# A state-space layer's prologue on one core: responses in column groups, norm sums per step, merged scans, tables built kind by kind

**Trace summary.** One profiled execution on the slowest core, in us unless ns is written; L12 is line 12 of the kernel. 1 busy time (PEld: TensorE's weight loads), 2 busy tenths in 40 slices (PEclk: granted clock), 3 DMA queues, 4 the chain that ended last, 5 costly groups with the idle time before them and its releaser, 6 DMA issues.

```text
span 1222.1 us, 25292 instructions
## 1 busy us (share of the span) xinstructions
PE 1144.1 (94%) x9672; PEld 1123.6 (92%) x9672; DVE 733.3 (60%) x1252; ACT 457.8 (37%) x754; POOL 412.4 (34%) x831
## 2 busy tenths in 40 slices
PE   4999769999999999987988779999999999999998
PEld 4998659999999999987988668999999999999998
DVE  6867865687873377754335752445777623677731
ACT  5425673444441144424431123334444411444420
POOL 6016768777867677771020650000000000000000
PEclk9998899999999999998975689999999999999999
DMA  7322003233353232317553231222322322322322
GB/s 241 130 87 80 27 27 99 101 120 112 106 195 121 100 117 104 113 58 267 141 129 119 72 109 60 88 100 70 103 86 90 108 95 71 102 86 87 112 90 105
DMA packets 51130, 129.06 MB, mean 106 GB/s; under 512 B 16897, under 2 KB 20209, under 8 KB 51073
## 3 DMA queue, kind: packets, MB, share of 16 engines
q1 hardware_dynamic: 46880, 115.54, 28.8%
q0 software_dynamic: 4192, 12.77, 2.8%
HBM read 109.79 MB, written 18.21 MB: 105 GB/s over the span
## 4 chain that ended last, share of the span: by engine, by line
PE 54%; POOL 27%; DMA 9%; issue 5%; DVE 4%; ACT 1%; SPq 0%; DVEq 0%; ACTq 0%
PE ps L1408 16%; PE ps L1410 16%; PE ps L1409 16%; POOL ptmp L483 5%; POOL rec L484 4%; POOL rec L487 4%; POOL ptmp L485 4%; POOL ptmp L486 4%; POOL ptmp L482 4%; DMA c_scr<-rec 3%; DMA g_scr<-rec 2%; DMA e_scr<-rec 2%; PE ps L1643 2%; PE ps L1687 1%; PE ps L1648 1%
## 5 line engine op out<-in xcount | busy, mean ns | idle before, releaser
L1408 PE MATMUL ps<-hx_hi,w_hi 128*128 128x260 f32 x1600 | 455.1, 284 | 18.5 <-DVE w_lo L907 12.1
L1410 PE MATMUL ps<-hx_hi,w_lo 128*128 128x260 f32 x1600 | 452.6, 283 | 0.0
L1409 PE MATMUL ps<-hx_lo,w_hi 128*128 128x260 f32 x1600 | 451.3, 282 | 0.0
L619 ACT ACTIVATE w_hi<-w_raw 128x1024 fp32r<-128x1024 f32 (+1 forms) x156 | 175.8, 1127 | 501.5 <-PE ps L1410 478.5
L1408 PEld LDWEIGHTS ps<-hx_hi,w_hi 128*128 128x128 f32 x1600 | 301.7, 189 | 21.3 <-DVE w_lo L907 12.7
L1410 PEld LDWEIGHTS ps<-hx_hi,w_lo 128*128 128x128 f32 x1600 | 301.6, 188 | 0.0
L1409 PEld LDWEIGHTS ps<-hx_lo,w_hi 128*128 128x128 f32 x1600 | 301.4, 188 | 0.1
L907 DVE TENSOR_TENSOR w_lo<-w_raw,w_hi 128x1024 fp32r<-128x1024 f32 (+1 forms) x156 | 209.6, 1344 | 115.7 <-ACT w_hi L619 115.4
L1408 PE MATMUL ps<-hid_hi,w_hi 128*128 128x260 f32 x704 | 200.3, 284 | 12.2 <-DVE w_lo L907 12.2
L1409 PE MATMUL ps<-hid_lo,w_hi 128*128 128x260 f32 x704 | 199.8, 284 | 0.0
L1410 PE MATMUL ps<-hid_hi,w_lo 128*128 128x260 f32 x704 | 199.8, 284 | 0.0
(11 more groups left out here) (257 smaller groups left out, 1683.2 us busy)
## 6 DMA issues: line engine op xcount, KB each, us to landing
w_raw<-in_wup SPq DMA_DIRECT2D x88, 512.0 KB, 3.2
w_raw<-in_wdn SPq DMA_DIRECT2D x32, 704.0 KB, 4.1
w_raw<-in_wglu SPq DMA_DIRECT2D x16, 512.0 KB, 3.2
w_raw<-in_wqkv SPq DMA_DIRECT2D x12, 512.0 KB, 3.3
w_raw<-in_wo SPq DMA_DIRECT2D x8, 512.0 KB, 3.5
g_scr<-rec POOLq DMA_DIRECT2D x8, 512.0 KB, 3.2
c_scr<-rec POOLq DMA_DIRECT2D x8, 512.0 KB, 3.1
wst<-g_scr SPq DMA_DIRECT2D x8, 512.0 KB, 7.5
```

The lines of the kernel that those rows point to most:

```text
L619: act.activation(w_hi[b][:, 0:kt * P], w_raw[b][:, 0:kt * P], ACT.Copy).then_inc(hi_done, 1)
L1408: pe.matmul(out, wh, xh, start=(k == 0), stop=False)
L1409: pe.matmul(out, wh, xl, start=False, stop=False)
L1410: ins = pe.matmul(out, wl, xh, start=False, stop=(k == kt - 1))
```

**Old kernel.**

| | us |
|---|---|
| median of 3 runs (lowest to highest) | 1223.31 (1222.53 to 1225.32) |
| the profiled execution's own time | 1223.88 |
| its span, first to last instruction | 1222.1 |
| PE busy in the span | 1144.1 |
| DVE, ACT, POOL busy | 733.3, 457.8, 412.4 |
| mean granted TensorE clock, as a share of full | 0.955 |

**Reference program.**

```python
def s5_mixer(h, st_re, st_im, a_re, a_im, log_dt, b_re, b_im, c_re, c_im, d_skip, w_glu):
    n, l, _ = h.shape
    ab_re, ab_im, bb_re, bb_im = s5_discretize(a_re, a_im, log_dt, b_re, b_im)
    u = h.astype(F32).reshape(n, l, N_SSM_GROUPS, SSM_GROUP)
    bu_re = jnp.einsum('nlgc,gpc->nlgp', u, bb_re)
    bu_im = jnp.einsum('nlgc,gpc->nlgp', u, bb_im)
    ...
    _, _, xr, xi = lax.associative_scan(complex_affine_combine, (a_r, a_i, bu_re, bu_im), axis=1)
    y = (jnp.einsum('nlgp,gcp->nlgc', xr, c_re.astype(F32))
         - jnp.einsum('nlgp,gcp->nlgc', xi, c_im.astype(F32)))
    y = y.reshape(n, l, D_MODEL) + d_skip.astype(F32) * h.astype(F32)
    z = jax.nn.gelu(y).astype(h.dtype)
    zz = z @ w_glu
    out = zz[..., :D_MODEL] * jax.nn.sigmoid(zz[..., D_MODEL:])
```

**Change tried.** Two places of the program: the DMA queue ahead of `dn01`, and everything from `dn01`'s tiles to the first `glu` unit.

- Tables are built kind by kind: all g, then all c, then all e. In `cmul` POOL no longer waits after the first and the fourth product. Each kind has its own semaphore, and the e tables alternate between two halves of `rec`. SP no longer waits for the tables ahead of the first `dn01` tiles.
- In `dn01`, ACT and DVE do a tile's norm work and `hg` first and split the next weights after it; `hg` comes ahead of the square. SP stores `hg` ahead of the next weight load.
- The ten gathers of a tile are shared: five on SP's queue, three and the two small ones on POOL's queue.
- The norm is computed per step on PE (`step_stat`): selection matrices put each step's sum on the right partitions, so that ACT and DVE handle 80 columns and no longer 520.
- Responses are turned round: `ccd` (32 columns) is stationary and the g table (128 columns) moves, and the four pairs of a part write four groups of 32 PSUM partitions, which means four column groups of PE. Four transposes for each half (`turn_responses`) bring them into the layout of before.
- DVE scales four tiles of `u_in`, POOL the other four. `states_in` of parts 0 and 1 stand between and behind the responses, and the Toeplitz matmuls no longer wait for `x_done`.
- Eight scans of 64 become two of 256 for each part, with a decay factor per column that is zero where a pair starts (`decays`, on ACT).
- `rots` has five buffers in two pieces each, loaded apart from `recs`.

```diff
-            sp.wait_ge(sem("scr_out"), 16 * 3 * NJ)
...
             load_unit("dn01", 0)
             load_unit("dn01", 1)
-
             sp.wait_ge(units_done, BASE["dn01"] + 2)
+            sp.wait_ge(sem("g_out"), 16 * NJ)
...
             for k in range(KT):
-                if k % 2 == 0:
-                    load_unit(*(("dn01", 2 + k // 2) if k < 4 else ("glu", k // 2 - 2)))
                 sp.wait_ge(sem("h_done"), k + 1)
                 sp.dma_start(h_scr[k * P:(k + 1) * P, :], tiles(hg, k)).then_inc(sem(f"h_out{k % 2}"), 16)
+                if k < 6:
+                    load_tile(*(("dn01", 2 + k // 2) if k < 4 else ("glu", 0)), k % 2)
                 if k >= 1:
                     u_tile(k - 1)
...
+                tt(t0, a_re, b_re, ALU.mult)
+                after(tt(t1, a_im, b_im, ALU.mult))
+                after(tt(o_re, t0, t1, ALU.add if conj else ALU.subtract))
...
             pool.wait_ge(units_done, BASE["glu"] + 2)
             for h in range(2):
                 pool.memset(toep[:, h * CH * 512:(h + 1) * CH * 512], 0.0).then_inc(sem("toep_zeroed"), 1)
-                for j in (4 + 2 * h, 5 + 2 * h):
-                    block_diagonals(j)
+                if h == 0:
+                    u_tile(KT - 1)
+                    for j in range(4, NJ):
+                        block_diagonals(j)
...
+            pool.wait_ge(sem("rstd_u_done"), 1)
+            pool.wait_ge(sem("u_in"), 16 * SPG * KT)
+            pool.wait_ge(sem("u_in_late"), 16 * (CH + 2 - SPG) * KT)
+            for k in range(KT // 2, KT):
+                v = u3[:, CH * k:CH * (k + 1), :]
+                pool.tensor_tensor(v, v, rstd_u[:].rearrange("p (o c) -> p o c", o=1).to_broadcast([P, CH, UW]),
+                                   ALU.mult).then_inc(sem("u_ready_late"), 1)
...
                 for ri in range(2):
-                    for q in range(JQ):
-                        at = (ri * JQ + q) * NC
-                        ins = dve.tensor_tensor_scan(
-                            zst[b][:, at:at + NC],
-                            mag8[:, JQ * j + q:JQ * j + q + 1].to_broadcast([P, NC]),
-                            vrot[ri][:, q * NC:(q + 1) * NC], 0.0, ALU.mult, ALU.add)
+                    ins = dve.tensor_tensor_scan(zst[b][:, ri * JQ * NC:(ri + 1) * JQ * NC], decay[b],
+                                                 vrot[ri][:], 0.0, ALU.mult, ALU.add)
...
+            def step_stat():
+                pe.wait_ge(sqs_done, KT * 3)
+                pe.wait_ge(sem("sel_made"), 1)
+                for c0 in (0, NS + NC):
+                    pe.matmul(ps[:, 0, c0:c0 + NS], ones[:], sqs[:, SEQ:TOK], start=True, stop=True)
+                for t in range(CH):
+                    at = (CH - 1 - t) * GC
+                    ins = pe.matmul(ps[:, 0, NS:NS + NC], sel_w[:, at:at + P], by_step(sqs[:, 0:SEQ])[:, t],
+                                    start=(t == 0), stop=(t == CH - 1))
+                ins.then_inc(stat_done, 1)
...
+                for ri in range(2):
+                    for q in range(JQ):
+                        ins = pe.matmul(ps[32 * q:32 * q + 32, 6, (j % 4) * P:(j % 4) * P + P],
+                                        ccd_view(j)[:, q, ri].rearrange("p e c -> p (e c)"), g4[:, q, ri, :],
+                                        start=(ri == 0), stop=(ri == 1), skip_group_check=True)
                 ins.then_inc(sem("resp_done"), 1)
...
+            for j in range(NJ):
+                responses(j)
+                turn_tables(j)
+                if j == 1:
+                    step_stat()
+                if j == 4:
+                    turn_responses(0)
+                if j == BOTH - 1:
+                    states_in(0)
+            states_in(1)
+            turn_responses(1)
```

More of the change, by code:

```diff
@@ L96, in trunk_program @@
         x, _ = place("x", KT * TOK)
-        w_raw, w_hi, w_lo = [], [], []
+        w_raw, w_hi, w_lo, w_end = [], [], [], []
         for b in range(2):
-            w_raw.append(place(f"w_raw{b}", NPAIR * P)[0])
-            w_hi.append(place(f"w_hi{b}", NPAIR * P, F32R)[0])
-            w_lo.append(place(f"w_lo{b}", NPAIR * P, F32R)[0])
+            for group, name, dt in ((w_raw, "w_raw", F32), (w_hi, "w_hi", F32R), (w_lo, "w_lo", F32R)):
+                t, off = place(f"{name}{b}", NPAIR * P, dt)
+                group.append(t)
+                w_end.append(off + 4 * KT * P)
         hx_hi, HX = place("hx_hi", KT * TOK, F32R)
@@ L138, in trunk_program @@
         recs = [place(f"recs{b}", JQ * 2 * P, at=D0 + 32768 + 4096 * b)[0] for b in range(2)]
-        rots = [place(f"rots{b}", 2 * JQ * NC, at=D0 + 40960 + 2048 * b)[0] for b in range(2)]
+        ROTS = 5
+        rots = [[place(f"rot{b}_{r}", JQ * NC, at=D0 + 40960 + 2048 * b + 1024 * r if b < 2 else w_end[2 * b - 4 + r])[0]
+                 for r in range(2)] for b in range(ROTS)]
         wst, _ = place("wst", GP * 2 * P, at=HX)
@@ L390, in _ @@
             sp.wait_ge(units_done, BASE["glu"] + 2)
-            load_step(0)
-            load_step(1)
+            load_unit("glu", 1)
+            sp.wait_ge(sem("c_out"), 16 * NJ)
+            for b in range(2):
+                sp.wait_ge(sem(f"e_out{b}"), 16 * NJ // 2)
+            load_rots(0)
+            load_rots(1)
+            load_recs(0)
             for h in range(2):
@@ L567, in _ @@
                 block_diagonals(j)
+            after(pool.memset(sel_w, 0.0))
+            pool.memset(sel_w[:, 112:112 + GC], 1.0 / D).then_inc(sem("sel_made"), 1)
             pool.wait_ge(hid_ready, 2 * NPAIR)
@@ L655, in body @@
                             norm_sd(0)
-                        if k:
+                        if k and name != "dn01":
                             split(u + 2, b, k)
@@ L660, in body @@
                         work(it, b, u)
-                first = n - 1 if name == "qkv" else 1 if name[:2] == "up" else 0
+                        if k and name == "dn01":
+                            split(u + 2, b, k)
+                first = n - 1 if name in ("qkv", "dn01") else 1 if name[:2] == "up" else 0
                 for it in range(first):
@@ L945, in body @@
                             take(it, b, u)
-                        if k and (not waits_norm or name == "qkv"):
+                        if k and (not waits_norm or name == "qkv") and name != "dn01":
                             split(u + 2, b, k)
@@ new lines, in _ @@
+            for b in range(2):
+                dve.wait_ge(sem(f"e_out{b}"), 16 * NJ // 2)
+            skip(0)
+            for j in range(BOTH):
+                weights_out(j)
+                if j == 2:
+                    dve.wait_ge(sd_done, 3)
+                    dve.reciprocal(rstd_u[:], rstd2).then_inc(rstd_done, 1)
+                    dve.wait_ge(rstd_done, 3)
+                    dve.sem_inc(sem("rstd_u_done"), 1)
+                    dve.memset(decay[0].rearrange("p (q c) -> p q c", q=JQ)[:, :, 0:1], 0.0
+                               ).then_inc(sem("decay_zeroed"), 1)
+                if j == 4:
+                    responses_out(0)
@@ L1625, in _, with tables, turn_tables, responses @@
             stage("dn01", hid_hi, hid_lo, (hid_ready, NPAIR))
-            norm_stat(2)
-            pe.wait_ge(evac, BASE["glu"] + 2)
-            for j in range(NJ):
-                g4 = wst[:, j * 1024:(j + 1) * 1024].rearrange("p (q r n) -> p q r n", q=JQ, r=2)
+            def tables(j):
+                return wst[:, j * 1024:(j + 1) * 1024].rearrange("p (q r n) -> p q r n", q=JQ, r=2)
+            def turn_tables(j):
+                g4 = tables(j)
+                if j == 1:
+                    pe.wait_ge(evac, BASE["glu"] + 2)
+                if j >= 2:
+                    pe.wait_ge(sem("wst_act"), j - 1)
+                    pe.wait_ge(sem("wst_dve"), min(j - 1, BOTH))
+                for q in range(JQ):
+                    for ri in range(2):
+                        m = 2 * q + ri
+                        ins = pe.transpose(ps[:, turn_bank(j) + m // 4, (m % 4) * P:(m % 4) * P + P],
+                                           g4[:, q, ri, :], ident[:])
+                ins.then_inc(sem("g_turned"), 1)
+            def responses(j):
+                g4 = tables(j)
                 if j == 0:
```

338 lines of the change are left out of this document (193 added, 145 removed).

**After the run.** Change in run time: -3.9%.

| | us |
|---|---|
| changed kernel, median of 4 runs (lowest to highest) | 1174.22 (1172.17 to 1175.44) |
| kernel before, median of 4 runs beside it | 1222.92 (1216.60 to 1225.32) |
| ratio, 95% interval | 0.9607 (0.9583 to 0.9631) |
| profiled execution after: own time, span, mean clock | 1173.18, 1171.4, 0.985 |

The change gains 48.7 us on the medians, some 4%. The forecast was 1163 us with a range of 1154 to 1180: direction and range held, the point was 11 us too low. The span fell by 50.7 us (1222.1 to 1171.4), and the first `glu` matmul comes 50.7 us earlier too (744.34 to 693.65 us), so all of the gain and all of the miss lie ahead of `glu`.

A forecast was written before the change was run, and what follows sets the result against it. From 544 to 744.5 us it saw three limits: a held-back load, a half-clock PE stream and a DMA queue in the loop. Gains of 14.9 + 26.5 + 19.1 = 60.5 off 1223.9 gave 1163 us, range 1154 to 1180.

The forecast's parts named there:

- Term 1: Start of dn01: PE's 12.2 us wait for w_lo and the half clock behind it go, 14.9 us gained.
- claim (b): In dn01, norm work plus split, some 6.2 us per tile, hides behind a PE unit of about 7.9.
- claim (c): Tables must end before 607 us; they end earlier than before, costed at nothing since 549 has 58 us of cover.
- outside it PE is busy and at full clock, and the change touches nothing there: Outside the stretch from 544 to 744.5 us, the change was taken to alter nothing.
- Term 2: From the end of dn01 to the first x_done: 56.5 us becomes 30, a gain of 26.5.
- no overlap: Rival for the responses: column groups do not overlap, 0.12 us each, 5 us more, 1168 us; chance 0.06.
- POOL sets the hand-over: Ahead of part 0, POOL's queue is the last to be ready, giving the first x_done at 30 us behind dn01.
- Term 3: The eight parts, from first x_done to glu: 65.6 us becomes 46.5, a gain of 19.1.
- each waits a little for the other: In the eight parts, PE and DVE both need 5.5 us per part, so the pace is 5.8.
- Half clock in the responses: Rival: the responses and transposes behind dn01 stay at half clock, 15 us more, 1178 us; chance 0.20.
- POOL later: Rival: POOL reaches the first x_done at 36 us, with 0.3 more a part, 8 more, 1171; chance 0.12.
- slower than before: Rival: in dn01, norm work ahead of the split outgrows PE's unit of 7.9 us, eating the 60.5; chance 0.01.

The follow-up runs named there:

- experiment 1: Kernel before, with SP's wait for all tables moved behind the loads of dn01's first four weight tiles: 1209.31 us, ratio 0.9856.
- experiment 4: Changed kernel, with the split of the next weights in dn01 ahead of the norm work again: 1174.12 us, ratio 0.9614.
- experiment 2: Changed kernel, with SP's wait for all tables put back ahead of dn01's first loads: 1175.35 us, ratio 0.9615.
- experiment 8: Changed kernel, with all scalings of u_in on DVE and none on POOL: 1173.08 us, ratio 0.9594.
- experiment 11: Changed kernel, with two rotation buffers, not five, and loads of parts 2 and on behind both halves of toep: 1188.95 us, ratio 0.9731.
- experiment 6: Changed kernel, with each part's two merged scans of 256 as eight of 64 again: 1177.56 us, ratio 0.9631.
- experiments 3: Changed kernel, with z_part(j-3) ahead of the rotation of part j on DVE, from part 3 on: 1168.12 us, ratio 0.9562.
- 5: Changed kernel, with POOL making the eight e tables ahead of the g and c tables: 1168.40 us, ratio 0.9558.
- z_efirst_dve: Changed kernel, with z_part ahead of the rotation, e tables first on POOL and all scalings of u_in on DVE: 1163.21 us, ratio 0.9523.
- z_efirst: Changed kernel, with z_part ahead of the rotation and the e tables first on POOL: 1161.70 us, ratio 0.9506.

**Why the prediction was near, and where it failed.**

**Term 1** was right to 0.1 us, with its mechanism (experiment 1). Its claim (b), splits behind the norm work hidden, holds: PE is busy for 63.00 of the 63 us of `dn01` in the windows after the change, and experiment 4 shows that the order is worth nothing. Its claim (c) held for the wrong weight: the prediction saw that the tables end earlier and costed it at nothing because `dn01` gave cover. They end 45 us earlier, which would have gained the whole term without moving the wait (experiment 2).

**The failed step** is in that same sentence of (c) and in "outside it PE is busy and at full clock, and the change touches nothing there". Reordering the tables moved wide POOL operations under attention, where PE is not always busy (64.58 of 83 us before, clock 0.88) and DVE sets part of the pace. `wo` starts at 179.96 and 180.46 us in the two traces with the old order of tables, at 181.8 to 184.6 in nine with g first, and at 176.8, 178.3 and 181.8 in three with e first. DVE's busy time in 100 to 183 us is 64.2 to 65.1 us, 67.3 to 69.8 and 61.5 to 62.5 in turn, without overlap. The last `qkv` matmul, ahead of attention, ends at 98.4 to 99.7 us in all fourteen traces. So 3.2 of the 4.7 us lost ahead of `dn01` in the profiled pair are lost in attention, and the edit that undoes it gains 5.8 by the medians. How much of one trace's loss is the tables and how much the execution stays open: the clock in attention differs from run to run too (0.84 to 0.90 in the windows of 100 to 183 us), and the e-first traces alone spread over 5 us. The last 1.5 us, in `up00` to `up01`, were not taken apart.

**Term 2** came out at 30.1 for 30, partly by luck: errors cancel. Responses cost 0.57 us for a part's 16 instructions, 0.036 each and not 0.0625; the lower bound of 0.03 was the true rate, and no overlap would have cost 0.111, close to the upper bound of 0.12. Yet PE was through part 0's Toeplitz part at 27.6 us, for 27 forecast: its waits up to there came to 5.5 us and not to 3. It stood ahead of POOL, as forecast, so its exact time mattered little. POOL's scalings took 7.42 / 4 = 1.86 each, for 2.0. But POOL was ready 22.5 us behind `dn01` (24.8 forecast) and DVE's scan of part 0 only at 23.6 (21 forecast): POOL waited 1.18 us for DVE. The two slow each other, 3.41 us for two scalings that take 1.55 alone, so "POOL sets the hand-over" was true only by way of DVE (experiment 8). Then part 0 took POOL 6.4 us and not 4.8, again beside DVE.

**Term 3** gained 14.1 and not 19.1. The rotations' waits did go, and are worth 13 to 15 us (experiment 11). The pace of 5.8 us was right for a loop without a stall: with `z_part` early the outputs from part 1 to part 7 are 5.5 to 5.9 apart, and the loop takes 45.2. That is 1.3 under the 46.5 only because those hold 2.7 for a half clock that was not paid there; without it the prediction had 43.8. What failed is the sentence "each waits a little for the other": it looked at rates and not at the order on DVE. DVE starts parts 1, 2 and 3 at 639.25, 644.21 and 649.86 us without a wait, and part 3 with the first `z_part` behind it takes 6.73, where the prediction had 5.5 for such a part. So the low half of part 0, behind the scans of part 3, is a wait of 4.28 us and about 2.4 at half clock (from the turn of part 1 to the next `states_in` it is 6.72 us, against 4.30 a part later). The kernel before had the same wait, there behind DVE's waits for the rotations, and its trace showed it with the half clock behind it:

```profile
PE ps L1704 <- DVE z_lo L1333: 10.8, 3, 4.4
```
```profile
695.59 1.19 PE L1704 MATMUL ps<-ident,yc 72*128 72x72 f32 x8 [3.32 <-DVE z_lo L1333]
696.57 3.62 PE L1687 MATMUL ps<-toep,u_in 128*72 128x128 f32 x16
```

The prediction put the whole stretch from 5.5 to 8.2 us a part down to the rotations and did not ask what stood behind them on DVE. The merged scan was mis-sized: 1.54 us per part on average for a forecast 1.1, a saving of 0.26 for 0.66 (experiment 6). The 2.7 us for the clock behind PE's standstill at the hand-over were not paid there: the clock stayed 1.00 over a wait of 2.60 and fell over that of 4.28.

**Rivals.** Half clock in the responses did not come in the trace after: 1.00 from 612 to 655 us, where before there was a stream of the same transposes at 0.50. But it is not gone for good. Of the ten traces in which the responses stand as in the change, six have one short piece of half clock, some 3.4 us, between the end of `dn01` and the first `x_done`: in the responses of parts 2 and 3 in experiments 3, 5, 6 and in z_efirst_dve, where PE's only wait since `dn01` is one of 0.4 us, and at `states_in` of part 0 in z_efirst and experiment 11, right behind one of 2.0. In 3, 5 and 6 the first `x_done` comes 1.0 to 1.5 us later behind `dn01` than in the trace after. So the length of the wait just ahead does not tell when the clock falls, and what keeps it up in one stream and not in the other was not tried. POOL later, no overlap and slower than before did not come either; the miss is made of causes that stood in none of the five. Two of the prediction's signs of being wrong did come: half clock for more than 6 us behind 607 (655 to 662 us), and outputs more than 6.5 us apart in two of seven steps. The half clock and the longer step (11.9 us) come from the order on DVE; the other (6.9) is there with `z_part` early too, with a PE wait of 1.33 us for POOL's `xst` in it.

**What to carry to other kernels.**

Before moving work of an engine that is off the path, look at what runs under it in its new place: GpSimd work under attention, where VectorE sets part of the pace, cost by the width of its instructions here and not by their total, so put the narrow ones there. Ask of a pipelined loop not only the rate of each engine but which item waits behind which on it; here moving `z_part` gained 6.1 us, about twice what merging the scans did (3.3 by the medians). And when two edits remove the same wait, undo each by itself, or its gain is counted twice.

**What the runs showed of the hardware.**

- fp32 matmuls with 32 stationary columns and 128 moving ones: 0.111 us per instruction in one column group, 0.030 in four, whatever the order of the groups. The Trainium skill ("TensorEngine Tiling (Array Packing)", Theoretical Speedup) gives up to 4 times for such tiles; measured, 3.8. A part's first 16 take 0.57 us and each further 16 take 0.44, which leaves an estimated 0.13 us for going over to this tiling and back, or for anything else that a batch pays once. With that taken out of both, it is 0.109 against 0.0275 us, 4.0 times.
- VectorE's scaling of 128x256 probabilities in SBUF takes 391, 439 or 475 ns on average in the same program of VectorE, with other work on GpSimd meanwhile: 0.35 us with none beside it, 0.66 on average where it overlaps a GpSimd operation of 256 columns (trace after). Its operations that read PSUM (L1437, 0.42 us) do not change.
- The clock of the same stream differs between traces: the stretch from the end of `dn01` to the first `x_done` has the clock at 1.00 throughout in four of ten, and some 3.4 us of half clock in six.
